# Splitting the first value projection by parts of h, and moving another projection into the second attention

### What does this kernel compute?

```python
# first mixer; h = modulate(rms_norm(x)), its shift and scale come from c_act @ ada_w
z = gelu(h @ w_in + b_in); u, v = split(z)
v = layer_norm(v, ln_g, ln_b)
v = einsum('gts,bnsgc->bntgc', w_s * causal, v) + b_s
y = (u * v) @ w_out
# even mixer: differential attention (a) and top-k attention (b)
a_q, a_k, a_v, b_q, b_k, b_v, i_q, i_k, i_w = split(h @ w_in)
score = einsum(relu(i_q . i_k), i_w)          # per token pair; the top 64 keys of each query are kept
o_a = diff_attention(rope(a_q), rope(a_k), a_v)
o_b = softmax over the kept keys(rope(b_q) . rope(b_k)) @ b_v
m = concat(o_a, o_b) @ w_out
```

### What was edited?

In the stream, the first parts of the first three value groups (`early`) are spread between the ada pieces, and their second parts (`late`) follow; TensorE does the first parts of all three groups, then the second parts. The variance of v goes from VectorE's statistics to ScalarE's accumulated Gelu and Square, and the normalisation of v to ScalarE. GpSimd's loads wait for the second part of value group 0 and are reordered. In the even mixer, `bv` comes after `bqk` and inside the attention's fill (with four fill steps ahead of the attention, and a lower rate from step 6 on), needed by the b part's value products; the top-64 steps of VectorE move with it.

```diff
+    add("bqk", "even_w_in_2", (0,), 8, split(1536, 2))
     add("bv", "even_w_in_2", (0,), 8, split(2560, 1))
-    add("bqk", "even_w_in_2", (0,), 8, split(1536, 2))
...
-    items = [ada[4], ada[0], ada[5], ada[1], main[0], ada[6], ada[2], ada[7], ada[3], main[1]]
-    ada, main = ada[8:], main[2:]
-
-    marks = [(0, 0), (4, 0), (18, 12), (26, 12), (46, 28), (54, 36), (60, 36), (70, 44), (82, 44), (92, 48)]
+
+    early, late = main[0:6:2], main[1:6:2]
+    items = [ada[4], ada[0], early[0], ada[5], ada[1], early[1], ada[6], ada[2], early[2], ada[7], ada[3], *late]
+    ada, main = ada[8:], main[6:]
+
+    marks = [(0, 0), (14, 12), (22, 12), (42, 28), (50, 36), (56, 36), (66, 44), (78, 44), (88, 48)]
...
+        wide = place("wide", [128, 2048], F32, side)
...
-        H_FREE = {3: "kv_v", 4: "gate1", 8: "bqk", 12: "ov"}
+        H_FREE = {3: "kv_v", 4: "gate1", 8: "bv", 12: "ov"}
...
-        EVEN_NEEDS = [(8, 0, "b")]
+        EVEN_NEEDS = [(8, 0, "b"), (8, 4, "bv")]
...
         def even_rate(i):
-            return 3 if i < 9 else 1
+            return 3 if i < 6 else 1
...
                 yield "b"
-                for _ in range(11):
+                yield from row_group("bv", 0, h(7), (s_sideact, ("v", "bv", 1)), fillp)
+                yield "bv"
+                for _ in range(4):
                     yield
...
-            rows("a_v", 0, h(0), (s_side, ("a_v", 0)))
-            rows("a_v", 1, h(0), (s_side, ("a_v", 1)))
+            for g in range(3):
+                row_begin("a_v", g, (s_side, ("a_v", g)))
+            for g in range(3):
+                for k in range(4):
+                    for m in range(2):
+                        row_products("a_v", g, of_group[("a_v", g)][0], k, m, h(0), pairs)
+            for g in range(3):
+                for m in range(2):
+                    for k in range(4):
+                        row_products("a_v", g, of_group[("a_v", g)][1], k, m, h(0), pairs)
...
-            rows("a_v", 2, h(0), (s_side, ("a_v", 2)), between=lambda: spatial_bias(0))
-            rows("a_v", 3, h(0), (s_side, ("a_v", 3)), between=lambda: spatial_bias(1))
-            for g in range(2):
-                whole("a_u", g, h(0), (s_gate, ("a_u", g)))
+            rows("a_v", 3, h(0), (s_side, ("a_v", 3)), between=lambda: spatial_bias(0))
+            whole("a_u", 0, h(0), (s_gate, ("a_u", 0)), between=lambda: spatial_bias(1))
+            whole("a_u", 1, h(0), (s_gate, ("a_u", 1)))
...
-                q.wait_ge(s_side, ("v", 1))
+                q.wait_ge(s_sideact, ("v", 1))
...
-            rows("bv", 0, h(7), (s_sideact, ("v", "bv", 1)), between=lambda: rope(("rope", "aqk", 1), "64", 4, misc))
             into_attention()
             fill = Fill(even_fill())
+            for n in range(4):
+                fill.step()
+                if n == 1:
+                    rope(("rope", "aqk", 1), "64", 4, t_r)
...
-                for _ in range(11):
+                yield from ahead.steps("bv", 0, "N")
+                scaled_rows("bv", bv, "bv", 0, "dn2", fillp)
+                yield "bv"
+                for _ in range(4):
                     yield
...
-            first_h(range(0, 4))
+            ahead.upto(0)
+            first_h((0, 1))
+            ahead.upto(1)
+            first_h((2, 3))
+            ahead.upto(3)
+            first_h((4, 5))
+            first_h((6, 7))
...
-                s = tb.of(("a_v", g))
-                q.then_inc(e.activation(v[:, :, 512 * g:512 * g + 512], s[:, :, :].rearrange("p (a b) t -> p a (b t)", a=2),
-                                        ACT.Gelu_apprx_tanh), s_sideact, ("gelu_v", g))
-
-            for g in range(4):
-                ahead.group("a_v", g, between=(lambda: first_h(range(4, 8))) if g == 0 else None, ahead=1 if g == 0 else NW)
+                s = tokens2(tb.of(("a_v", g)))
+                for a in range(2):
+                    ins = e.activation(v[:, a, 512 * g:512 * g + 512], s[:, a, :], ACT.Gelu_apprx_tanh, accum_out=v_sums[:, a, g:g + 1])
+                q.then_inc(ins, s_sideact, ("gelu_v", g))
+
+            for g in range(3):
+                ahead.upto(6 + g)
                 gelu_v(g)
-            q.wait_ge(s_side, ("aggr", 1))
-            q.then_inc(e.activation(rstd, mv[:, :, 1], ACT.Sqrt, bias=eps[:, 0:1]), s_sideact, "rstd")
+            ahead.upto(10)
+            gelu_v(3)
+            for a in range(2):
+                q.wait_ge(s_side, ("less_mean", a))
+                if a:
+                    q.wait_ge(s_sideact, ("v_sq", 0))
+                q.then_inc(e.activation(wide[:, :], v[:, a, :], ACT.Square, bias=v_mean[:, a:a + 1], accum_out=v_sq[:, a:a + 1]),
+                           s_sideact, ("v_sq", a))
+            q.wait_ge(s_sideact, ("v_sq", 1))
+            q.then_inc(e.activation(rstd, v_sq, ACT.Sqrt, bias=eps[:, 0:1], scale=1.0 / 2048), s_sideact, "rstd")
+            ahead.upto(11)
+            q.wait_ge(s_side, "less_mean")
+            for a in range(2):
+                q.then_inc(e.activation(v[:, a, :], v[:, a, :], ACT.Identity, bias=less_mean[:, a:a + 1], scale=rstd[:, a:a + 1]),
...
-            ahead.group("bv", 0)
-            scaled_rows("bv", bv, "bv", 0, "dn2")
             log_tables()
             fill = Fill(even_fill())
+            for _ in range(4):
+                fill.step()
...
-                        if i % 2:
-                            top64(i % 4 // 2)
+                        if i % 4:
...
+                yield "b"
+                yield from ahead.steps("bv", 0, "N")
                 ahead.limit = of_group[("even_out", 0)][-1] + 1
-                yield "b"
-                for _ in range(11):
+                yield "bv"
...
+            ahead.rest()
+            ahead.rest()
+            q.wait_ge(s_root, "x0")
+            q.then_inc(e.reciprocal(rsx[:, :], root[:, :]), s_rs, "x0")
             first_h(0)
+            for _ in range(3):
+                ahead.rest()
             first_h(1)
+            for _ in range(6):
+                ahead.rest()
+            first_h(2)
+            ahead.rest()
+            first_h(3)
+            ahead.upto(5)
...
+            q.wait_ge(s_ld["bin"], 0)
+
+            def with_bias(g):
                 s, before = tb.begin(("a_v", g), (s_sideact, ("gelu_v", g)))
                 q.wait_ge(*before)
-                q.wait_ge(s_ld["bin"], 0)
-                q.wait_ge(s_mm, ("a_v", g, "end"))
-                q.then_inc(tt(s[:, :, :].rearrange("p (a b) t -> p a (b t)", a=2), pairs.of(("a_v", g)).rows,
-                              bc4(binr[:, 512 * g:512 * g + 512], 2), ALU.add), s_side, ("a_v", g))
-                if g == 0:
-                    q.wait_ge(s_ld["ws"], 0)
-                    q.wait_ge(s_ld["cst"], 0)
-                    q.then_inc(tt(wsT[:, :, :], wsT[:, :, :], bc4(tri[:, :], 16), ALU.mult), s_side, "tri")
-                q.wait_ge(s_sideact, ("gelu_v", g))
-                for a in range(2):
-                    ins = e.bn_stats(bst[:, a, g, :], v[:, a, 512 * g:512 * g + 512])
-                q.then_inc(ins, s_side, ("bn", g))
-            q.wait_ge(s_side, ("bn", 3))
+                for m in range(2):
+                    q.wait_ge(s_mm, ("a_v", g, m))
+                    ins = tt(tokens2(s)[:, m, :], pairs.of(("a_v", g)).rows[:, m, :], binr[:, 512 * g:512 * g + 512], ALU.add)
+                q.then_inc(ins, s_side, ("a_v", g))
+
+            with_bias(0)
+            q.wait_ge(s_ld["ws"], 0)
+            q.wait_ge(s_ld["cst"], 0)
+            q.then_inc(tt(wsT[:, :, :], wsT[:, :, :], bc4(tri[:, :], 16), ALU.mult), s_side, "tri")
+            ahead.upto(6)
+            with_bias(1)
+            ahead.upto(7)
+            with_bias(2)
+            ahead.upto(9)
+            spatial_bias(0)
+            with_bias(3)
+            q.wait_ge(s_sideact, ("gelu_v", 3))
             for a in range(2):
-                q.then_inc(e.bn_aggr(mv[:, a, :], bst[:, a, :, :].rearrange("p g s -> p (g s)")), s_side, ("aggr", a))
+                q.then_inc(e.tensor_scalar(v_junk[:, a, :], v_sums[:, a, :], -1.0 / 2048, None, ALU.mult, ALU.add,
+                                           accum_out=v_mean[:, a:a + 1]), s_side, ("less_mean", a))
+            ahead.upto(10)
+            spatial_bias(1)
             q.wait_ge(s_sideact, "rstd")
             q.then_inc(e.reciprocal(rstd, rstd), s_side, "rstd")
             q.wait_ge(s_side, "rstd")
-            for a in range(2):
-                q.then_inc(e.tensor_scalar(v[:, a, :], v[:, a, :], mv[:, a, 0:1], rstd[:, a:a + 1], ALU.subtract, ALU.mult),
-                           s_side, ("v", a))
-            ahead.group("a_u", 0)
-            ahead.group("a_u", 1)
+            q.then_inc(tt(less_mean, v_mean, rstd, ALU.mult), s_side, "less_mean")
+            ahead.upto(12)
...
-            for i in range(4):
-                top64(1 - i % 2)
-            ahead.limit = of_group[("bqk", 1)][-1] + 1
+            ahead.limit = of_group[("bv", 0)][-1] + 1
```

(76 more changed lines are left out.)

### What did one profiled run look like?

The page is one execution under the profiler, slowest core; times in us unless marked ns, Lnnn a source line. Parts: engine busy times, 40 slices in busy tenths (PEclk is TensorE's granted clock), DMA queues, the critical chain, the costliest instruction groups (busy, mean ns, idle before and its releaser), DMA issues.

```text
span 1795.6 us, 21987 instructions
## 1 busy us (share of the span) xinstructions
PE 1720.5 (96%) x8926; PEld 1435.9 (80%) x8926; DVE 1166.2 (65%) x1598; ACT 884.9 (49%) x1241; POOL 7.5 (0%) x20
## 2 busy tenths in 40 slices
PE   3999999999999999999999979999999999999998
PEld 2798787878867888888888857888888889778887
DVE  6898788889656754565547866554565556675553
ACT  2445544365666444454444555444554445574442
POOL 0000000000000000000000000000000000000000
PEclk7999999999999999999999989999999999999999
DMA  9778487866713665655455414544564556335451
GB/s 389 287 277 315 177 328 299 330 272 246 275 67 111 244 221 179 216 189 182 170 193 194 141 48 152 188 176 178 197 211 176 176 202 232 118 141 184 171 196 47
DMA packets 54117, 363.43 MB, mean 202 GB/s; under 512 B 5744, under 2 KB 8944, under 8 KB 13056
## 3 DMA queue, kind: packets, MB, share of 16 engines
q1 hardware_dynamic: 52256, 351.47, 53.3%
q0 software_dynamic: 1760, 10.56, 1.5%
HBM read 360.95 MB, written 1.05 MB: 202 GB/s over the span
## 4 chain that ended last, share of the span: by engine, by line
PE 85%; DVE 9%; ACT 3%; DMA 2%; issue 1%; SPq 0%; ACTq 0%; DVEq 0%
PE pp L597 82%; DVE low L1733 2%; DVE raw L1746 2%; DMA raw<-in_w 2%; PE pp L847 2%; PE pp L779 1%; ACT wh L1252 1%; DVE hf L1877 1%; PE pp L923 1%; DVE tb L1733 0%; DVE x L1736 0%; DVE hl L1733 0%; ACT Pb L1490 0%; ACT PT L1499 0%; DVE bsb L1736 0%
## 5 line engine op out<-in xcount | busy, mean ns | idle before, releaser
L1733 DVE TENSOR_TENSOR low<-raw,wh 128x2048 fp32r<-128x2048 f32 (+3 forms) x331 | 636.7, 1939 | 357.0 <-ACT wh L1252 356.8
L1252 ACT ACTIVATE wh<-raw 128x2048 fp32r<-128x2048 f32 (+3 forms) x337 | 535.1, 1605 | 433.5 <-PE pp L597 309.9
L597 PE MATMUL pp<-wh,hh 128*128 128x512 f32 x1312 | 523.1, 399 | 25.6 <-ACT wh L1252 20.4
L597 PE MATMUL pp<-low,hh 128*128 128x512 f32 x1312 | 514.7, 392 | 3.3 <-DVE low L1733 3.1
L597 PE MATMUL pp<-wh,hl 128*128 128x512 f32 x1312 | 508.1, 392 | 3.8 <-DVE hl L1733 3.8
L597 PEld LDWEIGHTS pp<-wh,hh 128*128 128x128 f32 x1312 | 248.5, 189 | 82.1 <-ACT wh L1252 21.2
L597 PEld LDWEIGHTS pp<-wh,hl 128*128 128x128 f32 x1312 | 247.9, 189 | 58.1 <-DVE hl L1733 5.8
L597 PEld LDWEIGHTS pp<-low,hh 128*128 128x128 f32 x1312 | 248.8, 190 | 54.8 <-DVE low L1733 5.1
L597 PE MATMUL pp<-wh,hidh 128*128 128x512 f32 x592 | 232.0, 392 | 0.0
L597 PE MATMUL pp<-low,hidh 128*128 128x512 f32 x592 | 230.7, 390 | 0.0
L597 PE MATMUL pp<-wh,hidl 128*128 128x512 f32 x592 | 230.6, 390 | 0.0
(11 more groups left out here) (197 smaller groups left out, 1165.5 us busy)
## 6 DMA issues: line engine op xcount, KB each, us to landing
raw<-in_w SPq DMA_DIRECT2D x314, 1024.0 KB, 4.8
raw<-in_w SPq DMA_DIRECT2D x24, 768.0 KB, 4.3
gain<-in_w POOLq DMA_DIRECT2D x6, 512.0 KB, 5.0
bT<-in_rel POOLq DMA_DIRECT2D x1, 2048.0 KB, 11.5
cst<-in_csts POOLq DMA_DIRECT2D x1, 1029.0 KB, 9.4
xT<-in_xT SPq DMA_DIRECT2D x1, 1024.0 KB, 7.5
wsT<-in_ws POOLq DMA_DIRECT2D x1, 1024.0 KB, 13.7
binr<-in_bin POOLq DMA_DIRECT2D x1, 1024.0 KB, 17.2
```

Of the source, the lines that this page charges most:

```text
L597: return e.matmul(out, lhsT, rhs, start=start, stop=stop, skip_group_check=True)
L1252: q.then_inc(e.activation(wh[j % NW][:, c], raw[i % NRAW][:, c], ACT.Copy), s_wh, (j, part))
L1733: return e.tensor_tensor(out, a, b, op)
```

### What were the times without the change?

| what | us |
|---|---|
| measured time, median | 1797.22 |
| profiled execution, its own time | 1797.38 |
| its span | 1795.6 |
| PE busy in the span | 1720.5 (96%) |
| DVE busy | 1166.2 (65%) |
| ACT busy | 884.9 (49%) |
| 40 to 50 us: PE, DVE busy | 1.87, 8.22 |
| 100 to 120 us: PE, DVE busy | 20.00, 19.46 |
| 120 to 140 us: PE, DVE busy | 18.50, 17.71 |
| 1010 to 1020 us: PE, DVE busy | 10.00, 9.71 |

### Faster or slower?

The edit hardly moved the run time (-0.4%).

The changed kernel takes 1791.86 us (median of six runs, 1790.98 to 1793.29) against 1797.43 us for the kernel before in the same session. The ratio is 0.996, with a 95% interval from 0.9948 to 0.9972: faster, by 5.6 us in the medians. The profiled execution's span fell from 1795.6 to 1790.3 us, by 5.3 us. The forecast was 15 us.

A forecast was written before the change was run, and what follows sets the result against it. TensorE was taken to bound the kernel nearly everywhere (busy 96% of the span), so its idle time counts. 1797.2 us less 9 at the start and 6 in the even attention gave 1782 us, range 1775 to 1789.

The forecast's parts named there:

- the opening: Start of the kernel: two parts of TensorE work done earlier, 11 us, less 1.5 to 2, so about 9 us gained.
- the even attention: From 1040 to 1080 us: the value projection bv moves into TensorE's idle time, for a gain of 6 us.
- TensorE continuously busy from 50 to 51 us with three first parts done, gain 9 us: Kernel start: TensorE does three first parts instead of one during the ada pieces, continuous work from 50 to 51 us, 9 us gained.
- VectorE's saved statistics make room to keep the lead: VectorE, busy 19.46 of 20 us from 100 to 120 us, loses statistics and v's normalisation, so TensorE's lead is kept.
- The held-back loads might stall VectorE: GpSimd's 5 MB, held until about 42 us, stall bias and mask steps: 9 us lost, some 4 more; slower, chance 0.03.
- Low passes of 2.30 us each: VectorE at kernel start: two or three more low passes, 2.30 us each, before the last slices of h.
- Six of 10.6 us of idle time in the even attention are filled: From 1040 to 1080 us: bv, 11 us of TensorE work, fills 6 of 10.6 us idle on softmax steps.
- With the better clock in it: From 1040 to 1080 us, TensorE clock 0.74 and 0.84: the 6 us counted as filled include the gain from a better clock.

### Why was the prediction wrong?

The direction was right and the size was not: 15 us were forecast and 5.6 us measured (ratio 0.996, interval 0.9948 to 0.9972). Of the two terms, the opening was put at 9 us and is worth 3.2 us in the profiled executions, and the even attention was put at 6 us and is worth 1.7 us. The main cause is that TensorE's gain was booked as the kernel's. In the opening TensorE is 8.0 us ahead at its first spatial matmul (107.36 against 115.33 us), but VectorE, which makes the low part of every weight, gets only about 3 us ahead, and TensorE waits for it until it too is 3.2 us ahead (189.84 against 193.01 us at the first transposes after the mixer). With twelve of the ada pieces summed over half of their products, which makes VectorE's work some 13 us lighter between 69 and 160 us, the changed kernel's lead at the transposes was 8.2 us; the same cut took the kernel before only 1.2 us forward. So VectorE's work binds the opening after the change, and did not bind it before. Single traces of the same opening differ by 1.5 us at this landmark (leads of 3.1 to 4.5 us), so the size of the 3.2 us is uncertain by as much; the 5.0 us that the cut brought are clear of it.

- **TensorE continuously busy from 50 to 51 us with three first parts done, gain 9 us.** This held as far as TensorE's own start goes, and a little better: busy from 49.2 us, 8.0 us ahead at 107 us. It held because GpSimd's loads were held back. With the loads issued at 27 instead of 43 us, everything else as changed, TensorE waited 9.14 us for h's last slices up to 54 us, was 5.5 us later at the transposes, and the kernel took 1796.7 us against 1798.9 us for the kernel before in that session.

- **VectorE's saved statistics make room to keep the lead.** This is the step that failed in the opening. VectorE was busy 19.46 of 20 us from 100 to 120 us, which should have been read as: whatever TensorE gains, VectorE must gain too. It saves about 8 us of work and gives most of the gain back in idle time: 5.92 us for the held-back load of the constants and 3.68 us for the spatial matmuls, behind which two low passes now stand that were made ahead of them before the change. An account from 57.8 us to the start of the twentieth low pass shows it: before, VectorE needs 105.7 us for it and is busy 96.5 of them; after the change 102.5 us, busy 86.2. Ten us less of work (the statistics and the normalisation, and one low pass that it now makes before 57.8 us) became 3.2 us, since its idle time rose from 9.2 to 16.3 us. VectorE executes in program order, so a low pass whose weight had been rounded by 56 us began at 66.33 us, behind the mask product that waited. The Trainium skill says in "PSUM — Partial Sum Buffer", section "Engine vs sequencer instructions", that VectorE's queue is strict FIFO; the rows agree.

- **The held-back loads might stall VectorE.** This was named as the way to the slower side, at a cost of 13 us. The stall came, 5.92 us long, at the very instruction named, but cost little: with a semaphore of its own for the small mask load it shrank to 2.22 us and TensorE's transposes came only 0.8 us sooner, less than traces of the same opening differ, since VectorE then waited 2.7 us longer for weights whose raw pieces had not landed. In the changed kernel DMA moved 413 to 423 GB/s from 40 to 80 us. The Trainium skill's page "DMA: Bandwidth & Descriptors", section "Issuing engines are not separate DMA queues", says that transfers run on the same 16 DMA engines and interleave, whichever engine issued them. The runs agree: with GpSimd's loads issued early, VectorE waited 5.7 us for SyncE's ada pieces; issued late, the load of the constants took 19.8 us to land where it had taken 9.4 us.

- **Low passes of 2.30 us each.** They measure 2.28 us. The Trainium skill's page "VectorE: DVE Perf Modes", section "The TRN2 errata — SBUF-src ops pay a fixed extra latency per instruction", has 2291 ns for a float32 tensor_tensor add of 2048 columns; the low pass is a tensor_tensor of that size, and its 2.28 us agree.

- **Six of 10.6 us of idle time in the even attention are filled.** This failed. I read the idle time from 1040 to 1080 us, took bv for filler that fits there, and left out what bv covered: in the kernel before it ran from 999 to 1011.6 us, while VectorE, busy 19.53 of 20 us from 1000 to 1020 us, did four of the sixteen top-64 steps, three low passes and the rotation of the keys. After the change the attention's first scores come at 1003.33 instead of 1011.63 us, VectorE is busy 19.27 and 19.24 of 20 us from 1000 to 1040 us, and TensorE idles 4.1 us in a stretch where it idled 0.4 us. Its idle time from 1000 to 1100 us went from 11.0 to 10.2 us, no more. Without the top-64 steps these 4.1 us became 1.5 us and the even stretch 156.7 instead of 159.5 us; with them absent from both kernels the move was worth 3.0 us. Six to seven us of idle time behind 1040 us stay in either case; which link of the softmax chain holds them was not tried.

- **"With the better clock in it."** By the estimate that follows, the clock is all that the move brought as it stands. From 1040 to 1100 us the kernel before has granted clocks of 0.74, 0.84 and 0.91; if only the two levels of 1.2 and 2.4 GHz occur, that is 20.4 us at the lower one, an estimate worked out from these shares. The changed kernel has 0.91, 0.74 and 1.00, so 14.0 us, and a stretch of 159.5 us. Two other traces with the same even mixer had 7.2 us at the lower level and took 157.2 us, a third had 13.6 us and took 159.8 us; with the opening's part of the change alone, so with the even mixer of the kernel before, it was again 20.4 us and 161.2 us. By the slope from 159.5 to 157.2 us (2.3 us for 6.8 us) the kernel before would take some 159 us at 14.0 us of low clock, no more than the changed one (an estimate). The four traces of the changed even mixer average 158.4 us, so 1.7 us is one draw of a gain that lies between 1.4 and 4.0 us, and 2.8 us in their mean; this too is far from 6. The Trainium skill's "TensorE: Matmul & The Clock Gate", section "What's actually happening", says that the gate has just these two states and passes the lower rate when the engine has been idle; in this case the lowest share, 0.74, stands in both kernels in the window where TensorE idles most, 7.9 of 20 us before and 4.7 of 20 us after.

### What carries over to other kernels?

When TensorE is given work earlier, follow the engine that feeds it to the end of the stretch in which that one is nearly full: the kernel gains what the feeder gains, and the feeder's busy time plus its new waits say how much. Before moving a block of matmuls into idle time elsewhere, ask which engine was catching up while they ran. Loads that nobody needs yet are worth holding back while the first weights stream, and the wait that they cause later should be judged by what stands behind it, since removing it may only uncover the next one.

### What did the runs show that I had not expected?

- Issuing the same 5 MB of loads 16 us sooner cost 5.5 us at the transposes. Issued late they stall VectorE for 5.92 us, but taking 3.7 us of that stall away brought the transposes only 0.8 us forward.
- The same even mixer took 157.2 to 159.8 us in four profiled runs with nearly the same idle time (11.3 to 12.1 us of TensorE's waits), and the difference goes with the time at the lower granted clock, 7.2 to 14.0 us. A gain of 2 us read from one profile of such a stretch is within that.
- With the stall for the load of the constants grown to 7.2 us, a kernel whose VectorE had less to do later still came 8.2 us ahead: a wait early in a stretch is harmless when the engine has the slack to make it up.
